# Bias tables of three head groups made on four partitions and repeated by the store

**Trace summary.** The page is one execution under the profiler, slowest core; times in us unless marked ns, Lnnn a source line. Parts: engine busy times, 40 slices in busy tenths (PEclk is TensorE's granted clock), DMA queues, the critical chain, the costliest instruction groups (busy, mean ns, idle before and its releaser), DMA issues. The chain is left out here.

```text
span 1673.4 us, 24278 instructions
## 1 busy us (share of the span) xinstructions
PE 1563.3 (93%) x10372; PEld 1417.0 (85%) x10372; DVE 1172.6 (70%) x1231; ACT 774.8 (46%) x863; POOL 496.1 (30%) x298
## 2 busy tenths in 40 slices
PE   6999999999999999999987998557999998999998
PEld 6899999888899999998866897327888896798886
DVE  5656766888665576668877676884888567479863
ACT  5333554665443345447643462103756443366642
POOL 2703300245210051004888610360254100024520
PEclk9899999999999999999998998679999998899999
DMA  6574345555545443455542543003554544055552
GB/s 257 184 256 173 106 158 189 178 184 194 182 177 194 178 152 108 170 180 192 182 170 94 200 145 135 0 0 104 187 188 175 188 159 139 26 179 198 177 182 95
DMA packets 43687, 265.07 MB, mean 158 GB/s; under 512 B 4379, under 2 KB 9755, under 8 KB 14652
## 3 DMA queue, kind: packets, MB, share of 16 engines
q1 hardware_dynamic: 43580, 263.52, 44.5%
HBM read 259.31 MB, written 4.19 MB: 157 GB/s over the span
## 5 line engine op out<-in xcount | busy, mean ns | idle before, releaser
L1099 DVE TENSOR_TENSOR w_lo<-raw,w_hi 128x2048 fp32r<-128x2048 f32 (+2 forms) x246 | 578.4, 2352 | 206.7 <-ACT w_hi L810 204.6
L810 ACT ACTIVATE w_hi<-raw 128x2048 fp32r<-128x2048 f32 (+2 forms) x246 | 460.1, 1871 | 325.9 <-PE gemm L474 227.0
L474 PE MATMUL gemm<-x_two,w_hi 128*128 128x256 f32 x2176 | 400.5, 286 | 10.0 <-DVE x_two L1108 9.0
L474 PEld LDWEIGHTS gemm<-x_two,w_hi 128*128 128x128 f32 x2176 | 343.9, 194 | 12.7 <-DVE x_two L1108 9.7
L474 PE MATMUL gemm<-x_two,w_lo 128*128 128x256 f32 x1088 | 310.2, 285 | 0.0
L474 PEld LDWEIGHTS gemm<-x_two,w_lo 128*128 128x128 f32 x1088 | 211.2, 194 | 0.0
L501 PE MATMUL gemm<-y_two,w_hi 128*128 128x512 f32 x528 | 187.9, 401 | 9.8 <-POOL y_two L1754 5.5
L1663 POOL TENSOR_TENSOR tmp<-tmp 128x512 f32<-128x512 f32 x24 | 35.5, 1480 | 536.8 <-ACT tmp L836 536.6
L501 PE MATMUL gemm<-x_two,w_hi 128*128 128x512 f32 x448 | 156.7, 399 | 1.9 <-DVE w_lo L1099 1.4
L501 PE MATMUL gemm<-xb_two,w_hi 128*128 128x512 f32 x448 | 156.4, 398 | 0.0
L1751 POOL TENSOR_TENSOR cv<-cv,rstd 128x512 f32<-128x512 f32 x44 | 103.1, 2343 | 148.6 <-ACT cv L889 147.9
(11 more groups left out here) (344 smaller groups left out, 2985.4 us busy)
## 6 DMA issues: line engine op xcount, KB each, us to landing
raw<-in_weights SPq DMA_DIRECT2D x226, 1024.0 KB, 4.8
raw<-in_weights SPq DMA_DIRECT2D x16, 768.0 KB, 4.4
bias_table<-tab SPq DMA_DIRECT2D x3, 1024.0 KB, 5.4
bm<-bias_table SPq DMA_DIRECT2D x8, 384.0 KB, 6.2
raw<-in_weights SPq DMA_DIRECT2D x4, 576.0 KB, 3.7
h<-in_x SPq DMA_DIRECT2D x1, 1024.0 KB, 5.7
out_y<-tmp SPq DMA_DIRECT2D x4, 256.0 KB, 2.2
ang<-in_s_abt SPq DMA_DIRECT2D x3, 264.0 KB, 15.2
```

Of the source, the lines that this page charges most:

```text
L474: mm = pe.matmul(out, lhs, rhs, start=fresh and m == 0, stop=end and m == 2, skip_group_check=True)
L810: me.give(act.activation(w_hi[i % SPL][:, 0:n], raw[i % RAW][:, 0:n], ACT.Copy), w_hi_ready)
L1099: me.give(v.tensor_tensor(w_lo[i % RAW][:, 0:n], raw[i % RAW][:, 0:n], w_hi[i % SPL][:, 0:n].bitcast(F32), ALU.subtract), w_lo_ready)
```

**Old kernel.**

| | before |
|---|---|
| time, median of 3 (lowest to highest) | 1672.93 us (1672.78 to 1676.63) |
| profiled execution: its own time, its span | 1675.25 us, 1673.4 us |
| TensorE busy | 1563.3 us, 93% of the span |
| VectorE, ScalarE, GpSimd busy | 70%, 46%, 30% |
| DMA | 265.07 MB, mean 158 GB/s |
| mean granted clock of TensorE | 0.962 |

**Computes.**

```python
for gi, (window, dilation) in enumerate(ATTN_GROUPS):        # ((128, 1), (512, 4), (2048, 16))
    hs = slice(gi * 4, (gi + 1) * 4)
    half = window // (2 * dilation)
    buckets = _t5_buckets(dilation * np.arange(-half, half + 1))
    bias = rel_bias[buckets][:, hs].T                        # rel_bias: (32, 12)
    ...
    logits = einsum('bqhd,bqkhd->bhqk', qb, kb) * scale + bias[None, :, None, :]
    logits = where(valid, logits, -1e30)
```

**Patch.** The widened copy of `rel_bias` goes away. One product for each group of four heads puts four rows on four partitions, in three banks; one copy brings them to SBUF. The store of a group reads each of these four rows 128 times, with a source step of zero, and writes the same 1 MB in DRAM. The stores stay at blocks 8, 10 and 12. TensorE no longer waits for `tab_copied` and `rstd_ready` there, and GpSimd no longer waits for the tables before it clears `ub`.

```diff
-        relw = tile("relw", r_hid + 36 * K, [BUCKETS + 1, HEADS, P])
-        tab = tile("tab", r_gate, [P, 2, SLOTS, TAB + 1])
+        tab = tile("tab", r_gate, [SLOTS, GROUPS, TAB + 1])
...
             def store_table(g):
-                sp.wait_ge(tab_copied, g + 1)
-                load(tab_dram[g * SLOTS:(g + 1) * SLOTS].rearrange("h p n -> p h n"), tab[:, g % 2, :, :], tab_out[g])
+                sp.wait_ge(tab_copied, 1)
+                rows = tab[:, g:g + 1, :].to_broadcast([SLOTS, P, TAB + 1])
+                load(tab_dram[g * SLOTS:(g + 1) * SLOTS], rows, tab_out[g])
...
-            def table(g):
-
-                if g:
-                    me.take(tab_copied)
+            def table():
+
+                pe.wait_ge(hot_in, 16)
+                me.take(relb_ready)
                 mm = None
-                for s in range(SLOTS):
-                    mm = pe.matmul(A[:, s * BANK:(s + 1) * BANK], relw[:, g * SLOTS + s, :],
+                for g in range(GROUPS):
+                    mm = pe.matmul(A[0:SLOTS, (g + 1) * BANK:(g + 2) * BANK], relb[:, g * SLOTS:(g + 1) * SLOTS],
                                    hot[:, g * (TAB + 1):(g + 1) * (TAB + 1)], start=True, stop=True)
                 me.give(mm, tab_ready)
...
-                    if layer == 0 and j in (3, 5, 7):
-                        if j == 3:
-                            pe.wait_ge(hot_in, 16)
-                            me.take(relb_ready)
-                            pe.wait_ge(rstd_ready, 1)
-                        table((j - 3) // 2)
+                    if layer == 0 and j == 3:
+                        table()
...
-            def setup_table(g):
+            def setup_table():
                 me.take(tab_ready)
-                if g == 2:
-                    act.wait_ge(tab_out[0], 16)
-                me.give(act.activation(tab[:, g % 2, :, :].rearrange("p h n -> p (h n)"), A[:, :], ACT.Copy), tab_copied)
+                me.give(act.activation(tab.rearrange("p h n -> p (h n)"), A[0:SLOTS, BANK:4 * BANK], ACT.Copy),
+                        tab_copied)
...
-                me.give(v.memset(relb[BUCKETS:BUCKETS + 1, :], 1.0))
-                me.settle()
-                me.give(v.tensor_copy(relw[:, :, :], relb[:, :].rearrange("p (h o) -> p h o", o=1)
-                                      .to_broadcast([BUCKETS + 1, HEADS, P])), relb_ready)
+                me.give(v.memset(relb[BUCKETS:BUCKETS + 1, :], 1.0), relb_ready)
...
-                else:
-                    g.wait_ge(tab_ready, GROUPS)
                 me.give(g.memset(ub[:, :, :], 0.0), u_zero)
```

More of the change, by code:

```diff
@@ L973, in setup_trig @@
                 me.give(act.activation(ang[8][:, :], ang[8][:, :], ACT.Sin), trig_ready)
-            def setup_table(g):
+            def setup_table():
                 me.take(tab_ready)
-                if g == 2:
-                    act.wait_ge(tab_out[0], 16)
-                me.give(act.activation(tab[:, g % 2, :, :].rearrange("p h n -> p (h n)"), A[:, :], ACT.Copy), tab_copied)
-            setup = {1: setup_dt, 2: setup_mag, 3: setup_trig, 4: lambda: setup_table(0), 6: lambda: setup_table(1),
-                     8: lambda: setup_table(2)}
+                me.give(act.activation(tab.rearrange("p h n -> p (h n)"), A[0:SLOTS, BANK:4 * BANK], ACT.Copy),
+                        tab_copied)
+            setup = {1: setup_dt, 2: setup_mag, 3: setup_trig, 4: setup_table}
             mixer(0)
```

**Effect.** New time over old: 1.051, so slower.

| | before | after |
|---|---|---|
| time, median of 4 (lowest to highest) | 1674.78 us (1672.78 to 1678.50) | 1759.72 us (1757.96 to 1760.85) |
| ratio to before, 95% interval | | 1.051 (1.0494 to 1.0526) |
| profiled execution: its time, its span | 1675.25 us, 1673.4 us | 1760.85 us, 1758.9 us |

A forecast was written before the change was run, and what follows sets the result against it. TensorE, gapless from 44 to 150 us, bounds the stage. Stores from 57 us, three of 39.6 us plus five loads of 3.4 us, put block 13 at 197 instead of 112.1 us: 85 us later, 1758 us, range 1661 to 1775.

The forecast's parts named there:

- Four partitions are served by one sixteenth of the peak rate, 26.5 GB/s, 39.6 us a store.: Table stores at blocks 8, 10, 12: 1 MB from four partitions takes 39.6 us, where each landed 5.4 us after issue.
- The weights wait behind the store in the queue.: Same queue as the stores: five weight loads of 3.4 us between three stores put block 13's weights at 193 us.
- Block 13 moves from 112.1 to 197 us, and the end by the same 85 us.: TensorE at block 13: weights at 193 us, split by 197, against a start at 112.1; the end moves 85 us.
- The rival with four whole engines, 13 us a store.: Table stores: four whole DMA engines serve them; stalls of about 20 us against 11 gained give 1682 us; no separate chance.
- The product side is worth 11 us; with fast stores the kernel ends at 1662 us.: TensorE's table steps: 8.6 us plus 2 to 3 of clock; transfers stay hidden, 1673 minus 11; chance of faster 0.22.

**Why the prediction was right.**

The forecast was 1758 us, the measurement 1759.72. The main cause, shown by the runs: the store of each table now reads all of its 1 MB from partitions 0 to 3 and runs at 27 GB/s, about 38.9 us a store where one landed in 5.4 us before; the weights of the next two blocks (1 MB pieces, split in a high and a low part before TensorE uses them) stand behind each store in the same queue, and TensorE waits 89.7 us for them. With 128 table rows and the stores from 128 partitions, the single table step kept, the kernel took 1675.01 us, 1.0005 of before (0.9995 to 1.0015), so the whole loss goes with the store's source.

- *Four partitions are served by one sixteenth of the peak rate, 26.5 GB/s, 39.6 us a store.* It was an assumption, put in numbers by the highest rate in the trace before, 424 GB/s, and it held: 27.0 GB/s, 38.9 us. With the four rows moved to partitions 0, 4, 8 and 12 the store ran at 98 to 109 GB/s with the same busy share of the engines; with the rows on 0 to 3 and the stores cut in pairs of rows the busy share halved and the rate stayed at 24 to 26 GB/s. So the rate goes with the place of the rows, not with the number of engines or the 128 repeated reads.
- The Trainium skill's page SBUF — State Buffer, Door 1, states 27.6 GB/s for partitions 0 to 3 (one port) and 104 GB/s for 0 to 15 (four ports); these runs agree, with 27 GB/s and, on partitions 0, 4, 8 and 12, 98 to 109.
- *The weights wait behind the store in the queue.* They did: weights landed in pairs, 43.8 and 43.5 us apart. The prediction put five whole loads of 3.4 us between the stores. Most of a load moved on the other engines while the store still ran, and only the part on the store's four engines came behind it; the second of a pair followed in 2.46 us, and the weights of block 13, the first behind the third store, were there at 187.6 us, not 193.
- *Block 13 moves from 112.1 to 197 us, and the end by the same 85 us.* It started at 191.9 us and ended 82.7 us later than before, as the clock at 0.50 after the idle stretch made it 8.6 us long instead of 5.8. The sum had no term for that clock; it made up for about half of what the loads were too long. The other 2 us of the 84.9 lie behind block 13 and are less than the spread of single runs (1672.78 to 1678.50 us before). That the forecast came within 2 us is partly luck: the path and the store's price were right, and the errors of the smaller terms cancelled.
- *The rival with four whole engines, 13 us a store.* Four engines were what took part, by their busy share, but they didn't get their full rate from these partitions.
- *The product side is worth 11 us; with fast stores the kernel ends at 1662 us.* This step failed, though it didn't touch the forecast. The products did shrink, from 11.6 to 2.7 us, but with fast stores the kernel took 1675 us. The prediction took all that TensorE saves as time saved, since TensorE had no gap there. VectorE had one: 15.0 us for GpSimd's state-space coefficients, which must be done before VectorE may write the queries (`qt`) and split block 9. In the kernel before, the tables kept TensorE busy until about 3 us after that split. With the products gone TensorE waits 9.4 us at block 9. Eight GpSimd operations left out of that chain brought 1664.2 us with the short products (ratio 0.9939, 0.9918 to 0.9960) and nothing without them (1.0004, 0.9989 to 1.0019).

**What to carry to other kernels.**

A transfer that reads everything from a few neighbouring partitions isn't the same transfer with fewer source bytes: price it by the place of its rows, and look at what stands behind it in its queue and on its engines. Repeating the rows over 32 copies a head in the product cost TensorE next to nothing here (2.8 us for the six instructions against 2.7) and kept the store fast. And a gapless engine doesn't show how long it could be gapless with less work: look for waits of the others, of VectorE for GpSimd here, that its work has been covering.

**What the runs showed of the hardware.**

- DMA engines can be busy at a quarter of the rate that they reach elsewhere. A busy share of about 0.25 went with 27 GB/s on partitions 0 to 3 and with 98 to 109 GB/s on partitions 0, 4, 8 and 12; the share tells how many take part, not what they carry.
- That a transfer whose first dimension is 4 keeps about four engines busy, and one of 2 about two, is what the Trainium skill (DMA: Bandwidth & Descriptors, "Why a DMA increments its semaphore by 16 and not by 1") states; the share of 0.23 in the changed kernel and the tenths of the paired stores (1, where the changed kernel has 2) agree.
- A load that is issued behind a slow store on four engines needn't wait whole: the other engines moved their part while the store still ran (up to 355 GB/s in all, against 27 of the store alone), and the rest came at 109 to 114 GB/s when the store had ended. SyncE's instruction that issued such a load took up to 35.3 us.
- Two engines on partitions 0 to 3 moved a little less than four, 24 to 26 against 27 GB/s, and the kernel took 8 us more in its one run. Why is open.
